# Moving fill-in work of TensorE ahead of both score products in the loop of latent attention

### What does this kernel compute?

```python
def mla_attend(q, c_kv, k_rope, w_ukv, w_o):
    ...
    kv = (c_kv @ w_ukv).reshape(B, T, MLA_HEADS, MLA_NOPE_DIM + MLA_V_DIM)
    k_nope, v = kv[..., :MLA_NOPE_DIM], kv[..., MLA_NOPE_DIM:]
    k = jnp.concatenate([k_nope, jnp.broadcast_to(k_rope[:, :, None, :], ...)], axis=-1)
    o = blocked_attention(q, k, v, MLA_SCALE)     # softmax(q k^T) v, per head
    return o.reshape(B, S, MLA_HEADS * MLA_V_DIM) @ w_o

def ada_modulation(cond, w, b):
    mod = jax.nn.silu(cond) @ w + b
    return [m[:, None, :] for m in jnp.split(mod, 6, axis=-1)]
```

### What does the change do?

`ada` and `q_head` are issued ahead of the scores of both heads, as `k_heads` was. The `q_head` that stood in step `i = 4` goes to step `i = 3`, and the one of `i = 3` to `i = 0`. Every step from the third on begins with a wait for both copies (`a_pa`, `a_pd`) of the transposed probabilities that the step before has issued. ScalarE and VectorE take their part of the fill-in work (`q_out`, `ada_rows`) at the new places.

```diff
-            def mla_between(w):
-                p, i = divmod(w, NT)
-                if i == (1 if p else 0):
-                    if w:
-                        pe.wait_ge(a_ex, 2 * w)
-                    ada(0, 4 + p)
-                if i in (3, 4) and p + 1 < H // 2:
-                    pe.wait_ge(a_pa, w - 1)
-                    q_head(2 * p + i - 1)
-
             def mla_scores(w):
...
                 for par in range(2):
                     h = 2 * p + par
-                    if par:
-                        mla_between(w)
                     if w >= 1:
                         pe.wait_ge(a_ex, 2 * (w - 1) + par + 1)
                     if par and i == (1 if p else 0):
...
+                    if w >= 2:
+                        pe.wait_ge(a_pa, w - 1)
+                        pe.wait_ge(a_pd, w - 1)
+                    else:
+                        pe.wait_ge(q_ea, 2)
+                    if i == 0 and nxt:
+                        q_head(2 * p + 2)
+                    if i == (1 if p else 0):
+                        if w:
+                            pe.wait_ge(a_ex, 2 * w)
+                        ada(0, 4 + p)
                     if i == 2 and nxt:
-                        pe.wait_ge(a_pa, w - 1)
                         k_heads(p + 1)
+                    if i == 3 and nxt:
+                        q_head(2 * p + 3)
                     mla_scores(w)
 
+                    if i == 0 and nxt:
+                        pe.wait_ge(q_ea, 2 * p + 3)
                     if i == 2 and nxt:
                         pe.wait_ge(k_ea, p + 2)
                         pe.wait_ge(k_ed, p + 2)
-                    if i in (3, 4) and nxt:
-                        pe.wait_ge(q_ea, 2 * p + i)
+                    if i == 3 and nxt:
+                        pe.wait_ge(q_ea, 2 * p + 4)
                 if 1 <= w <= NW:
                     mla_pT(w - 1)
...
# ScalarE
+                    if i == 0 and nxt:
+                        q_out(2 * p + 2)
                     if i == 2 and nxt:
                         k_half(p + 1)
-                    if i in (3, 4) and nxt:
-                        q_out(2 * p + i - 1)
+                    if i == 3 and nxt:
+                        q_out(2 * p + 3)
...
# VectorE
+                    if i == (1 if p else 0):
+                        ada_rows(4 + p)
                     if i == 2 and p + 1 < H // 2:
                         k_half(p + 1)
                     n = 640 if i else P
                     for par in range(2):
-                        if par and i == (1 if p else 0):
-                            ada_rows(4 + p)
                         dve.wait_ge(a_s, 2 * w + par + 1)
```

### What does the profiler show before the change?

One profiled execution on the slowest core, in us unless ns is written; L12 is line 12 of the kernel. 1 busy time (PEld: TensorE's weight loads), 2 busy tenths in 40 slices (PEclk: granted clock), 3 DMA queues, 4 the chain that ended last, 5 costly groups with the idle time before them and its releaser, 6 DMA issues.

```text
span 1335.0 us, 20021 instructions
## 1 busy us (share of the span) xinstructions
PE 1256.9 (94%) x7823; PEld 721.2 (54%) x7823; DVE 591.0 (44%) x1510; ACT 332.1 (25%) x783; POOL 229.3 (17%) x296
## 2 busy tenths in 40 slices
PE   4999999999999899998989999999999998999995
PEld 3665466666645554444444455555785455444442
DVE  4221266566545754434352000001884566444446
ACT  4121355445422300000032000001983330000002
POOL 6220500100100011223220100004221001211230
PEclk8899999999999999999989999999999999999999
DMA  9512411221664479999671373135325435999966
GB/s 377 186 39 74 180 65 65 88 106 65 237 263 154 143 292 377 392 379 393 158 257 67 112 252 127 64 127 174 104 73 187 198 112 228 387 380 379 352 164 219
DMA packets 45165, 266.83 MB, mean 200 GB/s; under 512 B 6948, under 2 KB 13428, under 8 KB 31232
## 3 DMA queue, kind: packets, MB, share of 16 engines
q1 hardware_dynamic: 22672, 192.85, 36.8%
q0 software_dynamic: 16640, 51.73, 14.0%
q10 hardware_dynamic: 5760, 20.97, 4.0%
HBM read 230.19 MB, written 33.76 MB: 198 GB/s over the span
## 4 chain that ended last, share of the span: by engine, by line
PE 77%; DMA 12%; DVE 6%; issue 2%; ACT 2%; ACTq 0%; DVEq 0%; SPq 0%; POOLq 0%
PE PS L901 13%; DMA xrows<-big,info 11%; PE PS L1284 10%; PE PS L1124 10%; PE PS L1174 10%; PE PS L1191 5%; PE PS L1041 5%; PE PS L766 4%; PE PS L772 4%; PE PS L788 3%; PE PS L1081 3%; PE PS L1346 2%; PE PS L988 2%; DVE big L1692 2%; PE PS L1309 1%
## 5 line engine op out<-in xcount | busy, mean ns | idle before, releaser
L1124 PE MATMUL PS<-weights,ht 128*128 128x512 f32 x320 | 142.3, 596 | 1.7 <-DVE ht L1692 1.0
L1284 PE MATMUL PS<-ht,weights 128*128 128x128 f32 (+1 forms) x512 | 140.2, 434 | 1.5 <-PE PS L788 0.9
L901 PE MATMUL PS<-weights,ht 128*128 128x336 f32 (+1 forms) x320 | 119.6, 533 | 2.6 <-ACT ht L1471 1.6
L1174 PE MATMUL PS<-big 128*128 128x512 f32 x256 | 115.4, 603 | 3.5 <-DVE big L2145 3.5
L1284 PEld LDWEIGHTS PS<-ht,weights 128*128 128x128 f32 x512 | 77.8, 191 | 64.1 <-issue 64.1
L766 PEld LDWEIGHTS PS<-const,big 128*128 128x128 f32 (+2 forms) x611 | 74.8, 144 | 64.1 <-issue 36.2
L766 PE MATMUL PS<-const,big 128*128 128x128 f32 (+2 forms) x611 | 90.5, 285 | 19.3 <-DMA big<-hrows,info 5.5
L1599 ACT ACTIVATE big<-PS 128x256 f32<-128x256 f32 x34 | 13.1, 385 | 336.0 <-PE PS L1174 336.0
L1124 PEld LDWEIGHTS PS<-weights,ht 128*128 128x128 f32 x320 | 59.0, 190 | 69.1 <-issue 69.1
L901 PEld LDWEIGHTS PS<-weights,ht 128*128 128x128 f32 x320 | 61.7, 195 | 55.6 <-issue 42.1
L1692 DVE TENSOR_TENSOR big<-PS,big 128x512 f32<-128x512 f32 (+1 forms) x70 | 44.2, 672 | 98.0 <-DMA xrows<-big,info 49.9
(11 more groups left out here) (255 smaller groups left out, 1793.1 us busy)
## 6 DMA issues: line engine op xcount, KB each, us to landing
weights<-in_ada SPq DMA_DIRECT2D x22, 2048.0 KB, 8.7
big<-in_gu SPq DMA_DIRECT2D x16, 2048.0 KB, 18.4
weights<-in_gu SPq DMA_DIRECT2D x12, 2048.0 KB, 21.6
rows<-in_down SPq DMA_DIRECT2D x18, 1024.0 KB, 11.7
weights<-in_down SPq DMA_DIRECT2D x16, 1024.0 KB, 16.1
ht<-in_gu SPq DMA_DIRECT2D x6, 2048.0 KB, 22.0
weights<-in_qkv SPq DMA_DIRECT2D x6, 2048.0 KB, 11.5
weights<-in_wo SPq DMA_DIRECT2D x4, 2048.0 KB, 8.3
```

The costliest lines, as they stand in the source:

```text
L901: ins = pe.matmul(bank(4 + u % 2, n), lhs(k), rhs(k), start=(k == 0), stop=(k == ks - 1))
L1124: ins = pe.matmul(bank(4 + j), OT[:, k, t * P:(t + 1) * P], w[j][:, k, :], start=(k == 0), stop=(k == KD - 1))
L1174: ins = pe.matmul(bank(0), gatT[:, k, :], w[:, k, :], start=(k == 0), stop=(k == KD - 1))
L1284: ins = pe.matmul(bank(bb, n1 - n0), w[:, k, m * P:(m + 1) * P], hT[:, k, n0:n1], start=(k == 0), stop=(k == KD - 1))
```

### How fast was the old version?

| | |
|---|---|
| time, median of 3 runs | 1330.77 us (1330.59 to 1336.83) |
| time of the profiled execution | 1336.83 us |
| its span in the profile | 1335.0 us |
| PE busy | 1256.9 us (94%) |
| DVE busy | 591.0 us (44%) |
| ACT busy | 332.1 us (25%) |
| share of PE in the chain that ended last | 77% |
| granted TensorE clock of the execution | 0.986 |
| the attention loop of layer 0 | about 160 to 361 us of the span |

### What did the forecast say?

The prediction took TensorE to bound the attention loop, busy for 24.35 of 25 us. Its terms, -4.5, +5.2, +2.8 and +1.5 us, summed to +5 us and 1335.8 us, with a range of 1331 to 1341.5 us.

### Did it help?

The kernel now needs 0.75% more time.

| | before | after |
|---|---|---|
| time, median of 6 runs | 1332.47 us (1330.59 to 1336.83) | 1343.33 us (1337.64 to 1345.92) |
| ratio after / before | | 1.0075 (95% interval 1.0053 to 1.0096) |
| profiled execution, its time | 1336.83 us | 1338.73 us |
| span in the profile | 1335.0 us | 1336.9 us |
| loop stretch in the trace | 206.86 us (155.17 to 362.03) | 216.19 us (151.00 to 367.19) |

The change makes the kernel slower, by 0.75%. The loop stretch runs from the first transposes of queries behind the value projection to the first matmul of the output projection. It is 9.33 us longer; at a median of 1332.47 us that is 0.70%, so the loop holds the measured loss.

What follows compares the result with a forecast made beforehand.

Steps and rivals of the forecast that it cites:

- The wait for the copies: At i = 3, after the short value product of i = 2: TensorE waits some 0.65 us in all 8 pairs, +5.2 us.
- The query transposes at i = 0: At i = 0, TensorE waits for ScalarE's read-out of the queries: 0.4 us in 7 pairs, +2.8 us.
- The modulation matmuls: ada ahead of both scores: about -4.5 us of removed waits (with a little of pair 0), about +1.5 us in the first step.
- the credit: After ada, TensorE's waits for VectorE's read-out go, covered by the first head's scores; with a little of pair 0, about -4.5 us.
- The charge: In the first step of the loop the score chain loses the cover of ada: about +1.5 us.

### Why was the prediction wrong?

The change was forecast to cost 5 us, by waits of TensorE alone, and to end at 1335.8 us, at most 1341.5. It cost 0.75% (1.0053 to 1.0096) and ended at 1343.33 us. The direction and the place were right, the size was not: a gain of 4.5 us that had been entered for one part of the change did not come.

**The main cause.** The change moves fill-in work to the front of a step and makes each step begin with a wait for two copies of transposed probabilities. TensorE bounds this loop (in the kernel before it was busy for 24.35 of 25 us), so a new wait in its stream lengthens it: 206.86 us before, 216.19 us after. With these waits alone put into the kernel before, the loop took 5.58 us more; with the query transposes alone moved, 3.43 us more; with the modulation matmuls (ada) alone moved, 0.02 us less. The sum, 9.0 us, is all but 0.3 us of the loss.

**The wait for the copies** was forecast at 0.65 us in each of 8 pairs, +5.2 us, because the short value product of the context tile (0.44 us) covers less than half of VectorE's copy (0.96 us). That held: eight waits of 0.6 us in the kernel with this wait alone. With VectorE's copy no longer waited for, and ScalarE's only where its banks are used next, the kernel after has a loop 4.98 us shorter: the moved work did not need VectorE's copy, as of the two copies only ScalarE's reads banks that this work writes.

The Trainium skill, in "PSUM — Partial Sum Buffer", section "Engine vs sequencer instructions", says that matmuls start and complete in program order. This case's traces agree: with the wait at its front, the whole step stood still for 0.6 us, though in the kernel before the same scores ran from 273.48 us, while the copy was under way until 274.06.

**The query transposes at i = 0** (the context tile) were forecast to wait 0.4 us for their read-out in 7 pairs, +2.8 us. The trace shows 0.34 us, six times, 2.1 us in all, and the loop with this part alone 3.43 us more: 0.48 us up to the first of the short value products and 2.95 us behind it. The wait was right; what the other 1.3 us are, no new wait of the matmuls shows.

**The modulation matmuls are the step that failed.** They were credited with -4.5 us, since the scores of the first head now cover VectorE's read-out, and charged 1.5 us for the start of the loop; -3 us in all. Moved alone, they left the loop as it was (206.84 us against 206.86; the time's ratio was 0.9982, 0.9962 to 1.0002). It is the credit that did not come. From the first short value product to the last, where 4.2 us of it were to be gained, ada alone made the loop 0.4 us longer (178.08 us against 177.71). The charge came about as forecast in the whole change: up to the first short value product the kernel after takes 1.3 us more even without the wait for VectorE's copy (16.35 us against 15.07). With ada alone the start was 0.4 us shorter, since there ada fills the 0.88 us in which the first scores wait for ScalarE's read-out of queries; in the whole change query transposes stand ahead of ada and wait those 0.88 us themselves.

The read-out waits did go (4.2 us). But ada between the scores of the two heads had been the cover for the first head's maximum and exponential. The value product of the same step waits for that exponential; its code says so (`pe.wait_ge(a_ex, 2 * (w + 2) + 1)`), and its output lies in PSUM bank 1, beside the last 128 columns of the first head's scores. In a pair of the kernel before, the maximum (L1922) and the exponential (L1553) run beside ada (L788), and the exponential begins 3.3 us ahead of the value product (L1081):

```profile
261.63 1.93 PE L788 MATMUL PS<-weights,condT 128*2 128x128 f32 x64
261.74 0.82 DVE L1922 TENSOR_REDUCE stats<-PS 128x1 f32<-128x640 f32 x1 [0.41 <-PE PS L1044]
262.65 0.79 ACT L1553 ACTIVATE rows<-PS,stats 128x640 f32<-128x640 f32 x1 [2.73 <-issue]
...
264.39 1.10 PE L1041 MATMUL PS<-big 96*128 96x512 f32 x2 [0.83 <-DVE modrow L1751]
...
265.97 1.31 PE L1081 MATMUL PS<-route,big 128*64 128x128 f32 x20
```

With ada ahead of both scores it begins 1.0 us ahead (266.94 and 267.97), 0.56 us of which the product waits: 3.9 us over 7 pairs in the kernel after, 4.2 us with ada alone moved. Another 0.18 us per pair, 1.3 us, passes between ada and the scores. The old wait was seen and the cover that stood beside it was not.

On that wait, the Trainium skill, "PSUM — Partial Sum Buffer", section "PSUM bank collisions raise a hardware error", says that a TensorE write and another engine's read must not meet in the same bank and partition quadrant, disjoint columns or not. By that the wait belongs to the choice of the bank, not to the data; no run here took the wait away or moved the product to another bank, so this is not shown.

**The rest of the miss.** Of the 7.5 us between 1335.8 and 1343.33, 4.3 us are the loop's (9.3 against 5), about the size of the credit that did not come. 1.7 us are the base: the prediction counted from a median of 1330.77 us in 3 runs, and 6 runs gave 1332.47. The last 1.5 us lie within the interval of the ratio (7.1 to 12.8 us), and no run here shows a cause for them.

### What carries over to other kernels?

Before a wait of the bounding engine is credited as a gain, ask what the work that caused it was covering: here, with ada moved alone, 4.2 us of waits went and 5.5 us of others came, for a gain of nothing. Put a wait just ahead of the instruction that needs it, and name only the buffer that it needs; taking out a wait for one copy too many at the head of each step made a loop of 216 us 5 us shorter. In a pipelined loop the odd step, here the one with the short product, sets what such a wait costs, so go through all the steps and not the usual one.

### What did the runs show of the hardware?

The time in which the same code reaches the loop falls into two groups: 155.17, 154.83 and 154.68 us in three traces, 151.00, 150.99 and 150.63 in three others. The granted clock of TensorE tells them apart. From 33 to 66 us of the span the kernel before had 0.90 and the kernel after 1.00 (the third number from the end; ahead of it stand the length in us and each engine's busy time and count, PE first, behind it the DMA share and GB/s):

```profile
33.00:66.00 33.00, 29.50 (x153) 19.75 (x154) 8.23 (x27) 5.98 (x17) 7.17 (x13) 0.90 0.52 193
```

```profile
33.00:66.00 33.00, 30.31 (x168) 20.72 (x169) 7.41 (x24) 6.16 (x17) 7.21 (x13) 1.00 0.51 184
```

From 66 us on both had 1.00 up to the loop. A value of 0.90 is a mean of the two levels, 1.2 and 2.4 GHz: from 42 to 45 us TensorE was busy for all 3 us in both, at 0.50 with 7 matmuls in the kernel before, at 1.00 with 12 in the kernel after. In the first 33 us TensorE was busy for about half the time: 16.68 us at a mean of 0.90 in the kernel before, 14.86 us at 0.95 in the kernel after. The code up to the loop is the same in all six kernels, so these 4 us are not put down to the change; from launch to launch of one kernel the clock differs too: in 18 launches of the kernel after its mean lay between 0.984 (a launch of 1346.36 us) and 0.993 (1337.64 us). They stand beside the 9.3 us that the change cost the loop.
